# Layer A of a hybrid decoder step: decode rounds directly behind the prompt pass, sink scaling on Pool, output transposes behind the rounds

## The chip, the cores and the metric

The kernel runs on one core of a Trainium2 chip. The metric is the device time of one execution in microseconds; several executions are timed and the median is given. The engines are TensorE (PE), VectorE (DVE), ScalarE (ACT), Pool (GpSimd) and SyncE (SP), which here only issues DMAs. Each works through its own queue of instructions in order, and they are synchronised by semaphores that the program writes out by hand.

## The reference

One inference step of a decoder with two layers, in float32. It handles 512 tokens of one new prompt and 32 sample tokens (8 sequences of 4 new tokens). Each layer is a half-step SwiGLU FFN (1024 to 2816 to 1024), a token mixer, and a second FFN, each followed by a LayerNorm of `ALPHA*x + sublayer(x)`. Layer A's mixer is sliding-window attention (window 128, 16 query heads of 64, 4 key/value heads) with learned sinks; layer B's is dilated attention with three groups of heads. What matters here is layer A's mixer:

```
qkv = x @ w_qkv                                   # 1024 -> 1536
s   = q k^T * SCALE + bias(distance)              # prompt: a band of 128 keys; sample: 128 cached keys + own
p, lse = softmax(s)
o   = p v
y   = (o * sigmoid(lse - sink)) @ w_o             # 1024 -> 1024
```

For the prompt it runs over 512 tokens in blocks of 128; for each of the 8 sample sequences it runs over its cache of 128 rows and its new tokens. Both sets of outputs go through the same `w_o`.

## The kernel before

Activations lie with features on the partitions: `z`, `xh`, `xl` are 128 x 8 x 544 tiles (8 chunks of 128 features, 512 prompt and 32 sample tokens). Every large product is done in three passes of matmuls on values split in a high (`xh`, `wh`) and a low part (`xl`, `wl`): ScalarE casts a weight tile to its high part (`split`, L1219), VectorE subtracts to get the low part (L1486), and TensorE multiplies (`gemm`, L737, L739, L741), 272 columns at a time.

The program is a list of phases; each engine has its own function that walks the same list: up and down projections, `qkv`, `wo`. The order of the work within a phase is that in which each engine's function issues it. Behind `qkv[0]` every engine runs layer A's mixer core in three steps.

1. `attention(pass_a, ...)`: the prompt pass, 32 units (8 pairs of heads, 4 blocks of 128 tokens). TensorE computes scores (L916), VectorE adds the bias and takes the maximum (L1623, L1627), ScalarE exponentiates (L1344), TensorE transposes the probabilities (L926) and multiplies with the values (L939), VectorE copies the outputs into `sb_oa`, tokens on the partitions (L1632). It uses all banks of PSUM.
2. VectorE computes the sink gates (`weights(0)`, L1647 to L1656, with two exponentials on ScalarE, L1359, L1360) from the pass's maxima and sums and from the sinks, which it has put in place just before (L1798, L1799), and scales `sb_oa` with four products of 128x1024 (L1660). Then `outputs_a()`: for each of 8 pairs of heads TensorE transposes four 128x128 blocks into one of the two banks 6 and 7 (L955), ScalarE copies the bank to `xh` (L1365), VectorE writes the rest to `xl` (L1672).
3. `decode(0)`: Pool waits for `ot_v`, the last of those subtractions, clears and fills buffers (L1939 to L1951; among them the queries spread over a mask of head halves, `dqd`, L1965), and SyncE, which waits for Pool's `d_zero`, loads the sample tokens' values. The decode buffers lie at the addresses of the prompt pass's, which is why Pool waits. There are 8 rounds, one for each sequence. In round n TensorE computes scores (L1008; they need queries n, `d_qd`, and Pool is at most two sequences ahead of them, `d_sc`), VectorE makes the softmax input (L1714 to L1724, among it a copy of one column of sinks, L1719), ScalarE exponentiates (L1403), TensorE transposes (L1020, L1021), ScalarE copies (L1410, L1411), TensorE multiplies with the new and the cached values (L1033, L1045), and VectorE masks and sums the heads (L1739, L1746). The keys of round n+1 are transposed in round n (L988) and copied by ScalarE (L1397). At the end VectorE duplicates the outputs (L1767), TensorE transposes them into banks 0 and 1 (L1079), and ScalarE and VectorE write the 32 sample columns of `xh` and `xl` (L1433, L1775).

Then comes the output projection `wo[0]`: 8 tiles of `w_o` of 128 columns, each 8 chunks x 6 matmuls. Its first matmul waits for `d_tv`, the last write of step 3. The first tile's weights are split before the pass; those of the second are split behind step 3.

Of the kernel before, what the change touches and what calls it, by code (L numbers as in the profile page):

```python
# [108 lines left out]
def build(nc, t, o):  # L109
# [4 lines left out]
    with ExitStack() as ctx:  # L114
# [79 lines left out]
        with ExitStack() as outer:  # L194
# [13 lines left out]
            with ExitStack() as s:  # L208
                DA = decode_regime(s, "a", 1, KV_A, kv_a)
# [279 lines left out]
        FIRST_KS = 3  # L489

# [240 lines left out]
        def _(pe):  # L731
# [112 lines left out]
            def project_wo(ph, n):  # L844
# [3 lines left out]
                for i in range(6):  # L848
                    pe.wait_ge(wl_rdy, ph.u0 + i + 5)
                    acc_ready(ph, n, i)  # L850
                    if i == 1:
# [96 lines left out]
            def outputs_a():  # L948
                for b in range(NBLK):
                    pe.wait_ge(ow_rdy, b + 1)  # L950
                for p_ in range(PAIRS):
                    if p_ >= 2:
                        pe.wait_ge(ot_v, p_ - 1)
                    for b in range(NBLK):
                        mm = pe.transpose(bank[6 + p_ % 2][:, b * P:(b + 1) * P], RA["o"][0][:, b, p_ * P:(p_ + 1) * P], ident[:])  # L955
                    mm.then_inc(ot_done, 1)
# [11 lines left out]
            def decode(layer):  # L968
# [3 lines left out]
                if layer == 0:  # L972
                    pe.wait_ge(ot_v, PAIRS)
                else:
                    pe.wait_ge(ot_v, PAIRS + 8)
# [75 lines left out]
                for n in range(NS + 1):  # L1051
# [13 lines left out]
                    if G > 1:  # L1065
# [9 lines left out]
                        if n < NS:  # L1075
                            scores_(n, 2)
                pe.wait_ge(d_dup, layer + 1)
                for n in range(NS):
                    mm = pe.transpose(bank[n // 4][:, (n % 4) * P:(n % 4 + 1) * P], D["ot"][:, n * P:(n + 1) * P], ident[:])  # L1079
                mm.then_inc(d_fin, 1)  # L1080
                pe.wait_ge(d_tv, layer + 1)
# [18 lines left out]
            for ph in phases:  # L1100
# [10 lines left out]
                elif ph.kind == "qkv":  # L1111
                    qkv_run(ph, n_norm)
                    if ph is qkv[0]:
                        attention(pass_a, ph.run)
                        outputs_a()
# [87 lines left out]
        def own_columns(layer, x, i, h):  # L1203

            rows = slice(h * HD, (h + 1) * HD)
            v = bank[i][rows, :].rearrange("p (s j) -> p s j", j=32)[:, :, 0:HEADS]
# [7 lines left out]
        def _(act):  # L1214
# [147 lines left out]
            def outputs_a():  # L1362
                for p_ in range(PAIRS):
                    act.wait_ge(ot_done, p_ + 1)
                    act.copy(xh[:, p_, 0:SEQ], bank[6 + p_ % 2][:]).then_inc(ot_a, 1)  # L1365
# [18 lines left out]
            def decode(layer):  # L1384
# [27 lines left out]
                if G == 1:  # L1412
                    keep_keys(0, 0)
                for n in range(NS + 1):
# [12 lines left out]
                    if G == 1 and n + 1 < NS:  # L1427
                        keep_keys(n + 1, 0)
                act.wait_ge(d_fin, layer + 1)
# [4 lines left out]
                last.then_inc(d_ta, 1)  # L1434

# [13 lines left out]
            for ph in phases:  # L1449
                if ph.kind == "qkv":  # L1450
                    run(ph)
                    if ph is qkv[0]:
                        attention(pass_a, ph.run)
                        weights(0)
                        outputs_a()
# [23 lines left out]
        def _(dve):  # L1479
# [161 lines left out]
            def weights(k):  # L1641
# [15 lines left out]
                n = HEADS if k == 0 else PAIRS  # L1657
                for b in range(NBLK):
                    v = R["o"][y][:, b, :].rearrange("p (h d) -> p h d", d=HD)
                    dve.tensor_tensor(v, v, tt[1][:, b, :, None].to_broadcast([P, n, HD]), ALU.mult).then_inc(ow_rdy, 1)  # L1660
# [398 lines left out]
```

## Time and profile before

| | us |
|---|---|
| median of 3 runs | 2887.96 |
| lowest and highest run | 2885.44, 2889.24 |
| profiled execution: span (it has no other time of its own) | 2890.1 |
| TensorE busy | 2733.8 (95%) |
| VectorE, ScalarE, Pool busy | 1067.7, 807.7, 663.9 |
| layer A: last copy of the prompt pass ends, in the span | 598.6 |
| layer A: first matmul of the output projection, in the span | 651.1 |

All positions are microseconds from the start of the span. A busy TensorE is not TensorE at its peak: its clock has two levels, and `PEclk` is the granted clock as a share of 2.4 GHz (0.50 is 1.2 GHz). In a timeline row, the bracket at the end says how long the engine was idle before the row and which instruction ended that. A row can merge several instructions (`x4`).

### The profile page before, as it was taken

How to read it: one execution, taken by the hardware profiler on the slowest of the kernel's cores; microseconds unless marked ns; L12 is line 12 of the kernel's file. 1: busy time of each engine (PE TensorE's matmuls, PEld its weight loads, DVE VectorE, ACT ScalarE, POOL GpSimd, SP SyncE). 2: the span in 40 equal slices, each digit the busy share in tenths (PEclk: the TensorE clock that was granted, in tenths of full speed). 3: DMA queues.
4: the chain of work that ended last, by engine and by line, in shares of the span. 5: the costliest groups of instructions: out<-in, count | busy, mean ns of one | idle time of the engine just before them, and what ended most of it. 6: DMA issues, size and time to landing. Idle time of an engine off the chain costs nothing. (4 is left out here: it accounts for less than half of the span.)

```text
span 2890.1 us, 55378 instructions
## 1 busy us (share of the span) xinstructions
PE 2733.8 (95%) x22548; PEld 2607.1 (90%) x22548; DVE 1067.7 (37%) x1707; ACT 807.7 (28%) x1566; POOL 663.9 (23%) x705
## 2 busy tenths in 40 slices
PE   7999998969999998999998999999987998999998
PEld 6999998848999998999998899889986667999997
DVE  2222234555322225222235423544245444422224
ACT  3222212543222213222222422433243222322222
POOL 2222321013322132222321112111211113222231
PEclk9999998989999999999999999999998999999999
DMA  7776734103566654666532134222427993566641
GB/s 248 243 242 221 203 105 111 33 17 129 200 216 216 207 168 141 218 216 211 199 116 80 48 103 129 67 68 68 126 66 263 396 390 108 197 216 216 223 158 45
DMA packets 460502, 478.99 MB, mean 166 GB/s; under 512 B 55886, under 2 KB 433951, under 8 KB 456120
## 3 DMA queue, kind: packets, MB, share of 16 engines
q1 hardware_dynamic: 454880, 464.85, 48.7%
q0 software_dynamic: 5392, 11.67, 1.4%
q8 instruction: 125, 2.05, 0.3%
q14 instruction: 41, 0.34, 0.0%
q10 hardware_dynamic: 64, 0.08, 0.0%
HBM read 463.55 MB, written 198.59 MB: 229 GB/s over the span
## 5 line engine op out<-in xcount | busy, mean ns | idle before, releaser
L737 PE MATMUL bank<-sb_xh,sb_wl 128*128 128x272 f32 x4368 | 944.5, 293 | 52.2 <-DVE sb_wl L1486 27.3
L741 PE MATMUL bank<-sb_xh,sb_wh 128*128 128x272 f32 x4368 | 934.6, 291 | 0.0
L739 PE MATMUL bank<-sb_xl,sb_wh 128*128 128x272 f32 x4368 | 931.3, 290 | 0.0
L1486 DVE TENSOR_TENSOR sb_wl<-sb_raw,sb_wh 128x1024 fp32r<-128x1024 f32 (+1 forms) x337 | 470.4, 1396 | 927.5 <-ACT sb_wh L1219 919.2
L737 PEld LDWEIGHTS bank<-sb_xh,sb_wl 128*128 128x128 f32 x4368 | 705.0, 191 | 59.9 <-DVE sb_wl L1486 30.2
L739 PEld LDWEIGHTS bank<-sb_xl,sb_wh 128*128 128x128 f32 x4368 | 705.2, 191 | 0.6
L741 PEld LDWEIGHTS bank<-sb_xh,sb_wh 128*128 128x128 f32 x4368 | 700.1, 191 | 0.0
L1219 ACT CAST sb_wh<-sb_raw 128x1024 fp32r<-128x1024 f32 (+1 forms) x337 | 374.1, 1111 | 949.0 <-PE bank L741 926.2
L737 PE MATMUL bank<-sb_hh,sb_wl 128*128 128x272 f32 x1408 | 309.2, 291 | 0.0
L739 PE MATMUL bank<-sb_hl,sb_wh 128*128 128x272 f32 x1408 | 304.8, 287 | 0.0
L741 PE MATMUL bank<-sb_hh,sb_wh 128*128 128x272 f32 x1408 | 304.6, 287 | 0.0
L1871 POOL CAST sb_hh<-sb_h 128x544 f32 x88 | 129.3, 1469 | 746.6 <-DVE sb_h L1500 746.6
L739 PEld LDWEIGHTS bank<-sb_hl,sb_wh 128*128 128x128 f32 x1408 | 227.4, 188 | 0.3
L737 PEld LDWEIGHTS bank<-sb_hh,sb_wl 128*128 128x128 f32 x1408 | 225.7, 188 | 0.7
L741 PEld LDWEIGHTS bank<-sb_hh,sb_wh 128*128 128x128 f32 x1408 | 225.4, 188 | 0.0
L1500 DVE TENSOR_TENSOR sb_h<-sb_sil,bank 128x272 f32<-128x272 f32 x176 | 69.1, 434 | 271.9 <-PE bank L741 271.9
L1231 ACT ACTIVATE sb_sil<-bank 128x272 f32<-128x272 f32 x88 | 35.0, 398 | 432.9 <-PE bank L741 432.9
L1873 POOL TENSOR_TENSOR sb_hl<-sb_h,sb_hh 128x544 f32 x88 | 130.4, 1481 | 14.4 <-POOL sb_hh L1871 14.4
L1514 DVE SCALAR_TENSOR_TENSOR sb_z<-bank,sb_z 128x272 f32<-128x272 f32 x96 | 38.4, 437 | 224.4 <-PE bank L741 224.4
L1844 POOL TENSOR_TENSOR sb_z<-sb_z,sb_rstd 128x544 f32<-128x544 f32 x48 | 76.2, 1625 | 160.0 <-ACT sb_rstd L1238 160.0
L1858 POOL TENSOR_TENSOR sb_sil<-sb_sil,sb_z 128x544 f32<-128x544 f32 x28 | 38.1, 1361 | 236.4 <-DVE sb_z L1514 236.4
L1705 DVE COPY sb_dkTb<-bank 128x512 f32<-128x512 f32 x72 | 49.1, 690 | 85.6 <-PE bank L988 85.6
(257 smaller groups left out, 2282.1 us busy)
## 6 DMA issues: line engine op xcount, KB each, us to landing
out_state_b_s<-in_cache_b_kv SPq DMA_DIRECT2D x176, 704.0 KB, 6.3
sb_dkvb<-in_cache_b_kv SPq DMA_DIRECT2D x144, 512.0 KB, 10.3
sb_raw<-in_ffn_w_gate SPq DMA_DIRECT2D x88, 512.0 KB, 3.9
sb_raw<-in_ffn_w_up SPq DMA_DIRECT2D x88, 512.0 KB, 4.4
sb_raw<-in_ffn_w_down SPq DMA_DIRECT2D x64, 704.0 KB, 4.8
sb_raw<-in_attn_b_w_qkv SPq DMA_DIRECT2D x72, 512.0 KB, 3.8
out_state_b_s<-in_cache_b_kv SPq DMA_DIRECT2D x32, 1016.0 KB, 7.8
out_state_b_s<-in_cache_b_kv SPq DMA_DIRECT2D x44, 176.0 KB
```

The source lines that it names most:

```text
L737: pe.matmul(acc(s, h), third(hl, k) if slot == 2 else wl[slot][:, k, :], hi(k)[:, halves[h]], start=start and k == 0, stop=False)
L739: pe.matmul(acc(s, h), third(hh, k) if slot == 2 else wh[slot][:, k, :], lo(k)[:, halves[h]], start=False, stop=False)
L741: last = pe.matmul(acc(s, h), third(hh, k) if slot == 2 else wh[slot][:, k, :], hi(k)[:, halves[h]], start=False, stop=end)
L1219: act.copy(wh[j % 2][:, 0:ph.chunks, :], raw[j][:, 0:ph.chunks, :]).then_inc(wh_rdy, 1)
L1486: dve.tensor_tensor(wl[j % 2][:, 0:ph.chunks, :], raw[j][:, 0:ph.chunks, :], v.bitcast(F32), ALU.subtract).then_inc(wl_rdy, 1)
L1500: last = dve.tensor_tensor(h32[b][:, halves[h]], sil[b][:, halves[h]], acc(1, h), ALU.mult)
L1514: dve.scalar_tensor_tensor(v, acc(m % 2, h), 0.5 if down else 1.0, v, ALU.mult, ALU.add).then_inc(z_add[h], 1)
L1705: dve.tensor_copy(D["kT"][h.kT][:, h.first:h.first + h.chunks, 0:P], v).then_inc(d_kc[1], 1)
L1844: ins = pool.tensor_tensor(z[:, m, :], z[:, m, :], rstd[:], ALU.subtract)
L1858: pool.tensor_tensor(sil[0][:], z[:, 0, :] if m == 1 else sil[0][:], z[:, m, :], ALU.add).then_inc(s_add, 1)
L1871: pool.tensor_copy(hi, h32[b][:]).then_inc(hh_rdy, 1)
L1873: pool.tensor_tensor(lo, h32[b][:], hi.bitcast(F32), ALU.subtract).then_inc(hl_rdy, 1)
```

## The change

- The decode buffers of layer A get addresses of their own, beside those of the prompt pass (the inner `ExitStack` goes), and Pool no longer waits for the end of the pass or for `ot_v` before it prepares them.
- VectorE writes the sink constants before the pass. Behind the pass it computes the gates only; the four scalings move to Pool (`scale_heads`), one behind the queries of each of the sequences 1 to 4; the first waits for the gates (`cmb_v`, 7). ScalarE's two exponentials for the gates stand behind its copy of sequence 0's keys.
- `outputs_a` is no longer between the pass and the rounds. Pairs 0 to 3 are transposed behind the last round's value products, into banks 2, 3, 5, 7, pairs 4 to 7 behind the closing transposes, which go to banks 4 and 6. ScalarE and VectorE evict pairs 0 to 3 before and pairs 4 to 7 behind the 32 sample columns.
- The first tile of the output projection waits for `ot_v` chunk by chunk.

```diff
-            with ExitStack() as s:
                 DA = decode_regime(s, "a", 1, KV_A, kv_a)
+        TURN_BANKS, FIN_BANKS = (2, 3, 5, 7), (4, 6)
...
@@ TensorE: project_wo, outputs_a, decode
-                    if i == 1:
+                    if ph is wo[0] and i == 0:
+                        for k in range(KC):
+                            pe.wait_ge(ot_v, k + 1)
+                            mm = part(i, (0, 1), [k])
+                        mm.then_inc(mm_done, 1)
+                    elif i == 1:
...
+            def outputs_a(pairs):
+                for p_ in pairs:
+                    pe.wait_ge(ow_rdy, NBLK)
+                    if p_ >= len(TURN_BANKS):
+                        pe.wait_ge(ot_v, p_ - len(TURN_BANKS) + 1)
                     for b in range(NBLK):
-                        mm = pe.transpose(bank[6 + p_ % 2][:, b * P:(b + 1) * P], RA["o"][0][:, b, p_ * P:(p_ + 1) * P], ident[:])
+                        mm = pe.transpose(bank[TURN_BANKS[p_ % len(TURN_BANKS)]][:, b * P:(b + 1) * P],
+                                          RA["o"][0][:, b, p_ * P:(p_ + 1) * P], ident[:])
...
-                if layer == 0:
-                    pe.wait_ge(ot_v, PAIRS)
-                else:
+                if layer:
                     pe.wait_ge(ot_v, PAIRS + 8)
...
+                if layer == 0:
+                    outputs_a(range(4))
                 pe.wait_ge(d_dup, layer + 1)
                 for n in range(NS):
-                    mm = pe.transpose(bank[n // 4][:, (n % 4) * P:(n % 4 + 1) * P], D["ot"][:, n * P:(n + 1) * P], ident[:])
+                    mm = pe.transpose(bank[FIN_BANKS[n // 4]][:, (n % 4) * P:(n % 4 + 1) * P], D["ot"][:, n * P:(n + 1) * P], ident[:])
                 mm.then_inc(d_fin, 1)
+                if layer == 0:
+                    outputs_a(range(4, PAIRS))
...
@@ ScalarE: decode
                 if G == 1:
                     keep_keys(0, 0)
+                    weights(0)
...
+                if layer == 0:
+                    outputs_a(range(4))
                 act.wait_ge(d_fin, layer + 1)
...
                 last.then_inc(d_ta, 1)
+                if layer == 0:
+                    outputs_a(range(4, PAIRS))
...
@@ VectorE: weights, behind qkv[0] (decode has outputs_a at the same two places as ScalarE's)
-                for b in range(NBLK):
+                for b in range(NBLK if k else 0):
...
-                        attention(pass_a, ph.run)
                         mo = RA["mo"][0]
+                        dve.wait_ge(bias_ld, BIAS_LD[0])
                         for b in range(NBLK):
                             dve.tensor_scalar(mo[:, b, 0, :], RA["sink"][:], -1.0, None, ALU.mult)
                         dve.memset(mo[:, :, 1, :], 1.0).then_inc(sink_rdy, 1)
+                        attention(pass_a, ph.run)
...
                         weights(0)
-                        outputs_a()
                         decode(0)
@@ Pool
+            def scale_heads(b):
+                if b == 0:
+                    pool.wait_ge(cmb_v, 7)
+                v = RA["o"][0][:, b, :].rearrange("p (h d) -> p h d", d=HD)
+                pool.tensor_tensor(v, v, RA["t"][1][:, b, :, None].to_broadcast([P, HEADS, HD]), ALU.mult).then_inc(ow_rdy, 1)
...
-                pool.wait_ge(pv_done, ps.u0 + ps.units + 2)
+                if layer:
+                    pool.wait_ge(pv_done, ps.u0 + ps.units + 2)
...
-                if layer == 0:
-                    pool.wait_ge(ot_v, PAIRS)
...
                         last.then_inc(d_qd, 1)
+                        if layer == 0 and 1 <= n <= NBLK:
+                            scale_heads(n - 1)
```

## Rows read from the trace of the kernel before

**Rows 1.** The page: busy times, and a group of instructions with what ended its idleness.

```profile
PE 2733.8 (95%) x22548; PEld 2607.1 (90%) x22548; DVE 1067.7 (37%) x1707; ACT 807.7 (28%) x1566; POOL 663.9 (23%) x705
...
L1219 ACT CAST sb_wh<-sb_raw 128x1024 fp32r<-128x1024 f32 (+1 forms) x337 | 374.1, 1111 | 949.0 <-PE bank L741 926.2
```

**Rows 2.** Windows: length, busy PE, PEld, DVE, ACT, POOL, clock, DMA share, GB/s.

```profile
532.00:598.60 66.60, 63.65 (x464) 49.87 (x464) 47.75 (x130) 48.02 (x161) 1.20 (x3) 0.95 0.01 4
598.60:606.60 8.00, 0.00 (x0) 0.00 (x0) 7.14 (x18) 0.40 (x2) 0.00 (x0) 0.80 0.00 0
606.60:617.10 10.50, 6.74 (x32) 5.17 (x32) 5.34 (x8) 4.59 (x8) 0.00 (x0) 0.66 0.00 0
617.10:621.20 4.10, 0.69 (x2) 0.29 (x2) 0.00 (x0) 0.37 (x1) 3.56 (x12) 0.50 0.12 40
621.20:644.80 23.60, 20.34 (x286) 11.25 (x286) 13.71 (x54) 9.39 (x39) 3.68 (x15) 0.87 0.15 45
644.80:651.10 6.30, 1.09 (x8) 0.86 (x8) 3.26 (x7) 2.52 (x5) 0.00 (x0) 0.74 0.00 0
651.10:658.70 7.60, 7.57 (x48) 7.57 (x49) 1.23 (x1) 0.00 (x0) 0.00 (x0) 0.77 0.24 69
```

**Rows 3.** Timeline behind the prompt pass: start, duration, engine, line, operation, idle before.

```profile
598.32 0.29 DVE L1632 COPY sb_oa<-bank 128x128 f32<-128x128 f32 x1 [0.65 <-PE bank L939]
...
599.80 0.26 ACT L1359 ACTIVATE sb_ta<-sb_ta 128x64 f32<-128x64 f32 x1 [2.73 <-DVE sb_ta L1649]
...
601.93 4.63 DVE L1660 TENSOR_TENSOR sb_oa<-sb_oa,sb_ta 128x1024 f32<-128x1024 f32 x4
...
617.35 0.31 POOL L1939 MEMSET sb_dvna<- 128x256 f32 x1 [84.15 <-DVE sb_xl L1672]
...
621.24 1.30 PE L1008 MATMUL bank<-sb_dkTa,sb_dqda 128*32 128x160 f32 x16 [3.42 <-POOL sb_dqda L1965]
...
622.70 0.29 DVE L1714 SCALAR_TENSOR_TENSOR sb_dsma<-bank,sb_dbca 128x128 f32<-128x128 f32 x1 [5.62 <-PE bank L1008]
...
623.71 1.29 PE L1008 MATMUL bank<-sb_dkTa,sb_dqda 128*32 128x160 f32 x16 [0.55 <-ACT sb_dkTa L1397]
```

**Rows 4.** Timeline of the decode rounds, TensorE.

```profile
627.60 0.72 PE L1008 MATMUL bank<-sb_dkTa,sb_dqda 128*32 128x160 f32 x16
...
628.52 0.38 PE L988 MATMUL bank<-sb_ident,sb_dkva 128*128 128x128 f32 x2
...
630.07 0.73 PE L1008 MATMUL bank<-sb_dkTa,sb_dqda 128*32 128x160 f32 x16
```

**Rows 5.** Timeline of the last round and the closing.

```profile
644.16 0.61 PE L1045 MATMUL bank<-sb_dkva,sb_dpTa 128*32 128x256 f32 x8
...
646.80 1.09 PE L1079 MATMUL bank<-sb_ident,sb_dota 128*128 128x128 f32 x8 [2.02 <-DVE sb_dota L1767]
...
647.93 1.51 ACT L1433 CAST sb_xh<-bank 64x128 fp32r<-64x128 f32 x4 [4.27 <-PE bank L1079]
...
649.54 1.54 DVE L1775 TENSOR_TENSOR sb_xl<-bank,sb_xh 64x128 fp32r<-64x128 f32 x4 [2.79 <-ACT sb_xh L1433]
...
651.13 0.82 PE L737 MATMUL bank<-sb_xh,sb_wl 128*128 128x272 f32 x2 [3.24 <-DVE sb_xl L1775]
```

**Rows 6.** Instructions of one line: count, minimum/median/maximum ns, first and last start, shapes.

```profile
L1858 POOL TENSOR_TENSOR sb_sil<-sb_sil,sb_z x28: 1337/1363/1372, 351.9 to 2849.1; 128x544 f32<-128x544 f32 x28
...
L1862 POOL TENSOR_TENSOR sb_sil<-sb_sil,sb_sqb x28: 1347/2741/2753, 353.2 to 2850.4; 128x544 f32<-128x544 f32 x28
...
L1965 POOL TENSOR_TENSOR sb_dqda<-sb_dqTa,sb_half_rows x16: 249/254/258, 620.7 to 636.1; 128x32 f32<-128x32 f32 x16
...
L1514 DVE SCALAR_TENSOR_TENSOR sb_z<-bank,sb_z x96: 429/441/443, 316.5 to 2867.5; 128x272 f32<-128x272 f32 x96
```

**Rows 7.** Timeline at the start of the prompt pass.

```profile
532.47 0.49 DVE L1623 SCALAR_TENSOR_TENSOR sb_sta<-bank,sb_biasa 128x128 f32<-128x128 f32 x2 [1.68 <-issue]
```

**Rows 8.** TensorE's window in the rounds: busy, clock, DMA share.

```profile
626.60:646.70 20.10, 15.67 (x248) 0.98 0.16 45
```

More of the change, by code:

```diff
@@ L946, in attention @@
                 pe.wait_ge(oev_done, end + 2)
-            def outputs_a():
-                for b in range(NBLK):
[L950 to L953, printed above, removed]
+            def outputs_a(pairs):
[3 more added lines that the diff above has]
+                        pe.wait_ge(ot_v, p_ - len(TURN_BANKS) + 1)
                     for b in range(NBLK):
-                        mm = pe.transpose(bank[6 + p_ % 2][:, b * P:(b + 1) * P], RA["o"][0][:, b, p_ * P:(p_ + 1) * P], ident[:])
+                        mm = pe.transpose(bank[TURN_BANKS[p_ % len(TURN_BANKS)]][:, b * P:(b + 1) * P],
+                                          RA["o"][0][:, b, p_ * P:(p_ + 1) * P], ident[:])
                     mm.then_inc(ot_done, 1)
@@ L1205, in own_columns @@
             rows = slice(h * HD, (h + 1) * HD)
-            v = bank[i][rows, :].rearrange("p (s j) -> p s j", j=32)[:, :, 0:HEADS]
+            v = bank[FIN_BANKS[i]][rows, :].rearrange("p (s j) -> p s j", j=32)[:, :, 0:HEADS]
             dst = x[rows, :, SEQ + HEADS * i:SEQ + HEADS * (i + 1)]
@@ L1360, in weights, with outputs_a @@
                 act.activation(R["t"][2][:], R["t"][2][:], ACT.Exp).then_inc(cmb_a, 1)
-            def outputs_a():
-                for p_ in range(PAIRS):
+            def outputs_a(pairs):
+                for p_ in pairs:
                     act.wait_ge(ot_done, p_ + 1)
-                    act.copy(xh[:, p_, 0:SEQ], bank[6 + p_ % 2][:]).then_inc(ot_a, 1)
+                    act.copy(xh[:, p_, 0:SEQ], bank[TURN_BANKS[p_ % len(TURN_BANKS)]][:]).then_inc(ot_a, 1)
             def keep_high(r):
@@ L1453, in _ @@
                         attention(pass_a, ph.run)
-                        weights(0)
-                        outputs_a()
                         decode(0)
@@ L1656, in weights @@
                 step(dve.tensor_tensor(tt[1][:], tt[1][:], tt[3][:], ALU.mult))
-                n = HEADS if k == 0 else PAIRS
-                for b in range(NBLK):
+                for b in range(NBLK if k else 0):
                     v = R["o"][y][:, b, :].rearrange("p (h d) -> p h d", d=HD)
-                    dve.tensor_tensor(v, v, tt[1][:, b, :, None].to_broadcast([P, n, HD]), ALU.mult).then_inc(ow_rdy, 1)
+                    dve.tensor_tensor(v, v, tt[1][:, b, :, None].to_broadcast([P, PAIRS, HD]), ALU.mult).then_inc(ow_rdy, 1)
             def group_weights(r, y):
@@ L1667, in group_weights, with outputs_a @@
                 weights(1 + 2 * r + y)
-            def outputs_a():
-                for p_ in range(PAIRS):
+            def outputs_a(pairs):
+                for p_ in pairs:
                     dve.wait_ge(ot_a, p_ + 1)
-                    dve.tensor_tensor(xl[:, p_, 0:SEQ], bank[6 + p_ % 2][:], xh[:, p_, 0:SEQ].bitcast(F32), ALU.subtract).then_inc(ot_v, 1)
+                    dve.tensor_tensor(xl[:, p_, 0:SEQ], bank[TURN_BANKS[p_ % len(TURN_BANKS)]][:], xh[:, p_, 0:SEQ].bitcast(F32), ALU.subtract).then_inc(ot_v, 1)
             def keep_low(r):
@@ L1768, in decode @@
                                 D["oc"][:, :, None, :].to_broadcast([P, NS, 2, HD])).then_inc(d_dup, 1)
+                if layer == 0:
+                    outputs_a(range(4))
                 dve.wait_ge(d_fin, layer + 1)
@@ L1776, in decode @@
                 last.then_inc(d_tv, 1)
+                if layer == 0:
+                    outputs_a(range(4, PAIRS))
             dve.memset(tab[NUM_BUCKETS:NUM_BUCKETS + 1, :], 1.0).then_inc(setup, 1)
@@ L1803, in _ @@
                         weights(0)
-                        outputs_a()
                         decode(0)
```

## The prediction

> **What bounds the kernel now.** I read the page's busy line first. TensorE is busy 95% of the span, and the splitting casts on ScalarE spend 926 of their 949 us of idle time waiting for it [rows 1], so nearly everywhere the time is TensorE's, and work removed elsewhere is worth nothing. The change touches one stretch, the end of layer A's mixer, so the whole-kernel view decides nothing; the page's chain of waits covers only some 27% of the span and does not reach back there. Next I cut the stretch into windows [rows 2]: TensorE is busy 0 of 8.0 us (weights and sink scaling), 6.74 of 10.5 us (output transposes), 0.69 of 4.1 us (Pool's preparation), 20.34 of 23.6 us (rounds), 1.09 of 6.3 us (closing). Here the time is a serial chain over engines, to be followed in the timeline, from the last output copy, which ends at 598.61, to the first matmul of the output projection at 651.13: 52.5 us [rows 3 to 5].
>
> **The change, part by part.** Times are those of the profiled execution. The page has only its span, 2890.1 us and no end-to-end time of its own; that is 2.1 us (0.07%) above the median of the three runs, 2887.96, so I take differences from the trace and subtract them from the median.
>
> (a) *Start of the rounds.* Today VectorE's first softmax step of decode (L1714) starts at 622.70, which is 24.1 us after 598.61 [rows 3]. In between lie the four scalings (4.63), the output transposes with their two evictions per pair (10.5), Pool's memsets and copies, which begin only at 617.35, and the first scores at 621.24. All of that leaves this path. The buffers no longer overlay those of the prompt pass and the wait for its end is gone, so Pool does its 4 us of preparation during the pass. What is late next is VectorE's small weight chain. The sink constants move ahead of the pass (below), so it starts at about 598.65 instead of 599.02 and its third step ends at 599.4 instead of 599.77. ScalarE, however, first copies the keys of sequence 0: two transposes on TensorE (0.38 at full clock [rows 4]) from 598.7, a 0.37 us copy [rows 2], done about 599.65. Its exponentials then start 0.15 us ahead of today's 599.80, and VectorE, whose tail from there to the scaling takes 2.1 us today, is free at about 601.75. TensorE's first scores are done by then (start 599.9, 0.73 us at full clock). First softmax step: 601.75 for 622.70, **-20.95**.
>
> (b) *First rounds at full clock.* Today from 622.70 to the third scores at 627.60 takes 4.90 us, because TensorE came out of the stretch at 0.50, that is 1.2 GHz; sixteen score matmuls take 1.30 there and 0.73 later [rows 3, 4]. The steady interval is 2.47 (627.60 to 630.07). Laid out with the short durations, the same chain is: softmax step and exponential 1.45, two probability transposes, two copies and both value products 2.2, so scores number three at about 605.4, 3.65 us after the first step: **-1.25**. It loses all of this if the clock falls after the pass.
>
> (c) *Sink scaling on Pool.* Four products of 128x1024, one behind each queries product of sequences 1 to 4; behind them in Pool's queue wait the queries of sequences 2 to 5, and TensorE's scores wait for those. The trace has no Pool product of this size. Neighbours: 1363 ns for 544 elements from two full operands, 254 ns for 32 with repeated operands [rows 6]. In proportion to the first, 1024 elements are 2.57 us. Lower bound: VectorE's 1220 ns for the same product [rows 3]; upper: 5.2 us, from Pool's 2753 ns for 544 in the slow samples of the form whose median is 2741 [rows 6]. A line through both neighbours (a fixed cost, then 2.17 ns an element) gives 2.41. I take 2.57, the nearest in size. Pool starts at 601.85 and needs 2.57 + 2 x 0.25 = 3.07 per sequence: the queries of sequences 2 to 5 are ready at 604.9, 608.0, 611.1 and 614.1. The scores alone would come at 605.4 and then every 2.47 us, the last of these at 612.8. Held by Pool, with 0.1 for the handover, it is at 614.2: **+1.4**. At 1.2 us a product it would be 0; at 5.2 it is 601.85 + 4 x 5.7 + 0.1 - 612.8 = +11.9.
> The Trainium skill's "GPSIMD Engine Reference", section on side-by-side cycle accounting, gives 4497 ns for a Pool add of 2048 fp32 elements; half of that, 2.25 us as an estimate, would make this hold-up 601.85 + 4 x 2.75 + 0.1 - 612.8 = +0.2, and the sum 1.2 us smaller than mine. The line through both rows stands nearer to it than my value does.
>
> (d) *Output transposes behind the rounds.* TensorE has 2.0 us between its last value product (end 644.77) and the closing transposes, waiting for VectorE's mask, sum and copy [rows 5]. Sixteen transposes of pairs 0 to 3 go there: eight take 1.09, sixteen about 2.0, so the closing ones slip by 0.1 at most. ScalarE copies each pair in 0.55 (4.59 for eight [rows 2]) and is done by +3.0 after 644.77, its closing casts start at +3.16 today. VectorE's four subtractions (0.65 each, from 5.34 for eight) fill +2.0 to +4.6, where it waits today until +4.77 for those casts. Pairs 4 to 7: TensorE transposes them up to +5.3, ScalarE ends at +7.0, VectorE at +8.9. The projection's first tile now waits per 128 rows: rows 0 to 3 are there at +6.4 as today and occupy TensorE for 3 us, so rows 4 to 7 (+7.0, +7.6, +8.3, +8.9) come in time. The weights of tile 1, split behind them on both engines, are ready at +10.2; TensorE wants them at +12.4. All hidden; **+0.1**.
>
> (e) *Clock of the first projection tile.* Its 48 matmuls take 7.6 us today at a clock of 0.77, coming out of 3.1 us of idleness [rows 2]. With TensorE transposing until +5.3 the idle time before it is about 1.1 us; at full clock 48 x 0.126 = 6.05: **-1.5**.
>
> (f) *Sink constants ahead of the pass:* 0.5 us on VectorE, in the 1.68 us it idles before its first bias step [rows 7]. Zero; if that gap were shorter, at most +0.5. The transfers that start earlier (the new values, then four cache tiles as their places come free) fall into a stretch with a DMA share of 0.01 [rows 2]. Nothing.
>
> Sum: -20.95 - 1.25 + 1.4 + 0.1 - 1.5 = -22.2. From the projection on TensorE is the bound again, so the shift reaches the end. 2887.96 - 22.2 = **2865.8 us**.
>
> **Rivals.**
> *R1, one copy of VectorE's blocks behind Pool.* In each round VectorE copies one column from SBUF to SBUF (L1719). If it could not run beside a Pool product, each of the first four would end with the product, the fourth at 613.6 instead of 609.1, so 4.5 us later, of which 1.4 are in my sum: -19.1, 2868.9. Against it: beside Pool, VectorE's steps with one operand in PSUM keep 429 to 443 ns [rows 6]; but Pool's sum of two SBUF tiles doubles from 1347 to 2741 ns where VectorE works in SBUF too, so something is shared.
> Trainium skill, "SBUF — State Buffer", section "Who interferes with whom": the second port pair is exclusive, a VectorE copy within SBUF in the two-port mode fully blocks against a Pool instruction, one with a PSUM operand does not. By this rule R1's time follows, if a one-element copy enters that mode. The doubling above agrees with it for two SBUF inputs; no row shows the one-element case.
>
> *R2, TensorE stays cold.* Its first 5 us after the pass have large holes, and held by Pool the rounds keep it busy 0.86 x 2.47/3.07 = 0.69. The stage of output transposes, busy 0.64, ran at 0.66 [rows 2]. If all rounds ran at 1.2 GHz, like the one from the second to the third scores (3.9 for 2.47 [rows 3, 4]), (b) is lost, six further rounds cost 1.4 each, and Pool's hold-up vanishes in them: -20.95 + 8.4 + 0.1 - 1.5 = -13.9, 2874.0; with a cold projection tile 2875.5. Cold only at the beginning, the sum is -20.95 + 0.2 + 0.1 - 1.5 = -22.1, since Pool's queries are then in time: almost the forecast. Against it: 0.98 over 20 us of rounds [rows 8].
>
> *R3, slow Pool product.* At 5.2 us each (c) is +11.9: -11.7, 2876.3. It needs VectorE working two SBUF operands all the time, and in the rounds it has one or none.
>
> *R4, slower than before.* The same mechanism at another size: Pool paces rounds 2 to 5. All of the gain, 23.6 without (c), is used up when four products delay by that much: 4(x + 0.5) = 10.85 + 23.6, x = 8.1 us, 3.2 times my value and above the upper bound. With x = 9 it is 27.2 - 23.6 = +3.6, 2891.6. Only an operand repeated along 64 elements costing Pool far more than a read one would do it.
>
> *R5, the cover is not there:* Pool's preparation is still late (a DMA receipt it waits for), and the rounds start 4 us later than I say, today's length of it: 2869.8.
>
> **How the numbers follow.** Forecast 0.70, a cold beginning in it; R1 0.12; R2 0.08; R3 0.03; R4 0.01; R5 0.03; something downstream giving back most of it 0.03. The forecast's own range is 2862 to 2868: (c) down to 0, and 2 us either way for a median of runs that lie between 2885.44 and 2889.24. The range that should hold 8 times in 10 takes in R1 and R5 and goes towards R2: 2860 to 2873. A measurement of this kernel tells 0.2% (5.8 us) from nothing; every case but R4 and part of the last is beyond that: faster 0.96, same 0.03, slower 0.01.
>
> **What would show it.** Right: L1714 first at 601 to 602; Pool's memsets inside the pass; the scaling lines on Pool at 2.3 to 2.8 us; scores intervals near 2.5, the held ones near 3.0; the first projection matmul near 628.5 and a clock near 1.0 there. Wrong: rounds at 0.5 clock (R2); L1724 starting only when a Pool product ends (R1); Pool products above 4 us (R3); idle time ahead of L737 in the first projection tile, waiting for the late pairs, against (d).

## The result, and the profile after

The changed kernel takes 2867.04 us, the median of 5 runs (2866.48 to 2868.93), against 2889.24 for the kernel before in the same comparison: a ratio of 0.9919 (0.9908 to 0.9929), or 22.2 us less. The forecast was 2865.8 us, 22.2 us less than before. The interval of the ratio stands for 20.5 to 26.6 us, so the agreement to a tenth is chance. In a later comparison the same kernel took 2866.94 us against 2891.16, ratio 0.9916 (0.9903 to 0.9929). Single runs of it lie between 2862.99 and 2869.5. The profiled execution took 2866.48 us and its span is 2864.7 us.

The page's busy line hardly moves against [rows 1]: Pool has 7.7 us more in four instructions more, VectorE 5.4 us less in four less, TensorE 9.8 us less with the same 22548 matmuls. It does the same work at a higher mean granted clock, 0.980 for 0.973; 6.9 of the 9.8 us lie in the stretch shown below.

```profile
PE 2724.0 (95%) x22548; PEld 2599.5 (91%) x22548; DVE 1062.3 (37%) x1703; ACT 806.7 (28%) x1566; POOL 671.6 (23%) x709
```

The same windows as in [rows 2], now cut at 596.72, where this execution's last output copy ends. Columns: length, busy PE, PEld, DVE, ACT, POOL, clock, DMA share, GB/s.

```profile
596.70:599.80 3.10, 1.53 (x20) 0.86 (x20) 2.16 (x9) 1.04 (x4) 0.00 (x0) 1.00 0.12 42
599.80:620.30 20.50, 16.96 (x269) 9.68 (x269) 13.72 (x54) 8.97 (x38) 10.57 (x17) 1.00 0.17 51
620.30:626.70 6.40, 5.03 (x44) 4.25 (x40) 5.67 (x11) 5.19 (x12) 0.00 (x0) 1.00 0.00 1
626.70:633.00 6.30, 6.24 (x49) 6.24 (x50) 3.62 (x6) 1.38 (x2) 0.00 (x0) 1.00 0.11 29
```

Five windows have become three, ahead of the projection's first tile. The 22.6 us with weights, scaling, output transposes and Pool's preparation are 3.1 us; the rounds take 20.5 for 23.6 (the 23.6 hold the first scores, 1.5 us, which are in the window before them now); the closing keeps its length (6.4 for 6.3) but TensorE works 5.03 us of it instead of 1.09; the projection's first tile takes 6.3 for 7.6. Every window is at a granted clock of 1.00.

Since every part sits in this stretch, one measure serves for all kernels: microseconds behind the end of the prompt pass's last output copy. "Third" is the softmax step of the third sequence. The last column is the clock up to the first step, from there to the third, on to the first projection matmul, and in the projection's first tile.

| kernel | first softmax step | third | first projection matmul | its first tile done | clock |
|---|---|---|---|---|---|
| before | 24.09 | 30.36 | 52.52 | 60.39 | .67 .63 .92 .78 |
| after | 3.11 | 7.77 | 30.04 | 36.36 | 1.00 1.00 1.00 1.00 |
| after, second profile | 3.10 | 8.75 | 31.00 | 37.33 | 1.00 .70 1.00 1.00 |

The stretch is 24.0 us shorter (23.1 in the second profile), and what follows it in the span is the same: 2231.1 us before, 2231.6 after. The spans differ by 25.4 (2890.1 and 2864.7): another 1.9 us lie ahead of the stretch, where the prompt pass ends at 596.72 for 598.61. Over all profiles of this case this end lies anywhere between 593.1 and 598.6, so it is no effect of the change.

Now the rows that answer to [rows 3], VectorE first: start, duration, engine, line, operation, idle before.

```profile
596.43 0.29 DVE L1641 COPY sb_oa<-bank 128x128 f32<-128x128 f32 x1 [0.65 <-PE bank L944]
...
599.57 0.22 DVE L1665 TENSOR_TENSOR sb_ta<-sb_ta 128x64 f32<-128x64 f32 x1
599.83 0.29 DVE L1722 SCALAR_TENSOR_TENSOR sb_dsma<-bank,sb_dbca 128x128 f32<-128x128 f32 x1
600.13 0.14 DVE L1727 COPY sb_dsma<-sb_dsnka 128x1 f32<-128x1 f32 x1
```

The first softmax step (L1722, L1714 before) follows the last gate without idleness: VectorE is what is late now, by its small chain, as forecast. TensorE's first scores have ended by then, and the next rows show it in the rounds (the scores' line is L1011, L1008 before).

```profile
597.94 0.75 PE L1011 MATMUL bank<-sb_dkTa,sb_dqda 128*32 128x160 f32 x16 [0.55 <-ACT sb_dkTa L1403]
...
600.27 0.75 PE L1011 MATMUL bank<-sb_dkTa,sb_dqda 128*32 128x160 f32 x16 [1.21 <-DVE sb_dsma L1724]
...
603.13 0.73 PE L1011 MATMUL bank<-sb_dkTa,sb_dqda 128*32 128x160 f32 x16
```

Pool's timeline, with the moved preparation and the products:

```profile
533.20 0.31 POOL L1957 MEMSET sb_dvna<- 128x256 f32 x1 [2.02 <-DMA out_state_a_p<-sb_va]
...
599.87 1.90 POOL L1942 TENSOR_TENSOR sb_oa<-sb_oa,sb_ta 128x1024 f32<-128x1024 f32 x1 [62.45 <-DVE sb_ta L1665]
601.73 0.46 POOL L1983 TENSOR_TENSOR sb_dqda<-sb_dqTa,sb_half_rows 128x32 f32<-128x32 f32 x2
602.15 1.90 POOL L1942 TENSOR_TENSOR sb_oa<-sb_oa,sb_ta 128x1024 f32<-128x1024 f32 x1
...
606.71 1.90 POOL L1942 TENSOR_TENSOR sb_oa<-sb_oa,sb_ta 128x1024 f32<-128x1024 f32 x1
608.57 0.90 POOL L1983 TENSOR_TENSOR sb_dqda<-sb_dqTa,sb_half_rows 128x32 f32<-128x32 f32 x4
```

The preparation starts 64 us ahead of the first scores (597.94), which need it. A product takes 1.90 us and the next one starts 2.28 after it (599.87 to 602.15), less than a round's 2.48: Pool holds nothing up. Last, the closing, against [rows 5]:

```profile
619.71 0.61 PE L1048 MATMUL bank<-sb_dkva,sb_dpTa 128*32 128x256 f32 x8
620.25 1.97 PE L959 MATMUL bank<-sb_ident,sb_oa 128*128 128x128 f32 x16
622.38 1.09 PE L1084 MATMUL bank<-sb_ident,sb_dota 128*128 128x128 f32 x8 [0.16 <-DVE sb_dota L1775]
623.30 2.18 PE L959 MATMUL bank<-sb_ident,sb_oa 128*128 128x128 f32 x16
...
626.76 0.52 PE L737 MATMUL bank<-sb_xh,sb_wl 128*128 128x272 f32 x2 [1.28 <-DVE sb_xl L1785]
```

TensorE fills the 2.02 us before the closing transposes with sixteen others and the 3.24 us behind them with another sixteen; 1.28 us of idleness are left before the projection. From the last value product's end to the first projection matmul it is 6.44 us, 6.36 before.

### The profile page after: what moved, and what is told of

The parts are those of the page before. It is cut to its first block and busy times, and to the rows that moved or that the text cites. A ratio compares the mean times of both kernels' runs of the same rounds, so it can differ in the third digit from the quotient of the medians.

```text
span 2864.7 us, 55381 instructions
## 1 busy us (share of the span) xinstructions
PE 2724.0 (95%) x22548; PEld 2599.5 (91%) x22548; DVE 1062.3 (37%) x1703; ACT 806.7 (28%) x1566; POOL 671.6 (23%) x709
```

## The experiments

Ten runs. The theory is the prediction's list of parts (a) to (f); the rivals are its R1 to R5. The questions: what is each part worth alone; is Pool's pacing the mechanism it was said to be although it costs nothing here; what does the clock give and take; and can the closing be used further.

**Pool's preparation early, nothing else.** From the kernel before:

```diff
-            with ExitStack() as s:
                 DA = decode_regime(s, "a", 1, KV_A, kv_a)
...
-                pool.wait_ge(pv_done, ps.u0 + ps.units + 2)
+                if layer:
+                    pool.wait_ge(pv_done, ps.u0 + ps.units + 2)
...
-                if layer == 0:
-                    pool.wait_ge(ot_v, PAIRS)
```

> The kernel before with one part of the change: layer A's decode buffers have addresses of their own and Pool prepares them during the prompt pass; scaling and output transposes stay where they were. My theory (serial chain, each stage worth its own length): behind the output transposes only the key transposes (0.69), ScalarE's copy (0.37) and the first scores are left, so the first scores start 2.8 us earlier than at 621.24: 2.8 us faster than the kernel before, and the order of the other parts is unchanged. Rival 1: the whole 4.1 us window of Pool's preparation goes: 4.1 us. Rival 2: the stage is hidden or given back later: 0.

Measured: 2889.84 us, ratio 0.9997 (0.9988 to 1.0005). The interval runs from 3.5 us less to 1.4 us more, so the times can tell the expected 2.8 us neither from nothing nor from the whole; the trace has to decide. In the trace the first scores do come 19.69 us behind the pass instead of 22.63, the 2.9 us that the theory names. But the first tile is done at 59.76 for 60.39: 0.6 of them are left. What takes them back is in TensorE's rows of the first rounds and of the closing, here from a second profile of this kernel (stage end 59.61):

> The kernel before with Pool's preparation early, one more profile. In its first one the first scores came 2.9 us earlier, but the rounds began at clock 0.50 and the stage (last copy to the end of the first projection tile) was only 0.6 us shorter, 59.8 for 60.4. Theory: what the granted clock does in the rounds differs between executions, so this profile gives 57.5 to 60; rival: the clock always takes the gain back, and it is 59.8 again.

```profile
615.45 1.29 PE L1007 MATMUL bank<-sb_dkTa,sb_dqda 128*32 128x160 f32 x16 [0.55 <-ACT sb_dkTa L1396]
617.91 1.29 PE L1007 MATMUL bank<-sb_dkTa,sb_dqda 128*32 128x160 f32 x16 [0.55 <-ACT sb_dkTa L1396]
622.09 1.29 PE L1007 MATMUL bank<-sb_dkTa,sb_dqda 128*32 128x160 f32 x16
625.39 0.73 PE L1007 MATMUL bank<-sb_dkTa,sb_dqda 128*32 128x160 f32 x16
...
642.13 1.97 PE L1078 MATMUL bank<-sb_ident,sb_dota 128*128 128x128 f32 x8 [2.02 <-DVE sb_dota L1766]
```

Windows of the same profile, TensorE alone: length, busy, clock, DMA share, GB/s.

```profile
615.00:624.30 9.30, 8.17 (x74) 0.51 0.19 52
624.30:627.00 2.70, 2.24 (x38) 1.00 0.60 173
```

Three rounds of scores run at half clock (1.29 us each) where before there are two [rows 3, 4], and the intervals are 4.18 and 3.30 us for 3.89 and 2.47. That gives back 1.1 us. Another 0.9 go in the closing transposes, which take 1.97 us at half clock where they take 1.09 before, behind the same 2.02 us of idleness [rows 5], and 0.3 in the projection's first tile. Both profiles of this kernel show all three (clock 0.50 from the first to the third step and in the closing), and both profiles with the rounds as they were, of the kernel before and of the one with idle transposes below, show two slow rounds and closing transposes of 1.09 and 1.20 us. The second profile was expected to differ from the first, with the stretch between 57.5 and 60 us; at 59.61 it repeats it, as the rival on record had it. Its single further time, 2888.56 us, is in line. So this edit by itself moves work earlier and the low clock lasts longer: of 2.9 us gained on the chain, 2.3 are given back by TensorE's clock. Why the clock stays low for longer here isn't shown. Rival R2's mechanism is real; in the full change it costs nothing in one profile and 1.0 us in the other.

**The scaling back on VectorE, ahead of the rounds; all else as changed.**

```diff
-                for b in range(NBLK if k else 0):
+                for b in range(NBLK):
...
-                        if layer == 0 and 1 <= n <= NBLK:
-                            scale_heads(n - 1)
```

> The changed kernel with the four sink scalings back on VectorE, ahead of its first softmax step. Theory: they stand on the serial chain with 4 x 1.165 = 4.7 us, so 4.7 us slower than the changed kernel (about 2871.7, 17.5 below the kernel before); and TensorE then has an idle gap of some 6 us behind its first scores, so its clock may fall to 0.5 for the first rounds, up to 1.3 us more. Rival: Pool's products held the rounds up as I predicted (+1.4), so moving them back costs only 3.3 us.

Measured: 2873.68 us, ratio 0.9943 (0.9932 to 0.9955), and in a repeat 2876.45 us, 0.9949 (0.9935 to 0.9962).

> The same kernel without the additional transposes, beside it on the same chip: 43.0 us for the stage, clock 0.50 from the first to the third softmax step.

Both profiles end the stretch at 43.0 (42.98 and 43.06) for 36.36: the scaling on VectorE costs 6.6 us. 4.55 of them are its own length on the chain (first softmax step at 7.66 for 3.11). The other 2.1 us, more than the 1.3 that the expectation allowed, are by TensorE's rows of the repeat in the clock: scores number one have been done long before, then TensorE idles for 5.75 us, and the next scores take 1.29 us.

```profile
605.28 1.29 PE L1011 MATMUL bank<-sb_dkTa,sb_dqda 128*32 128x160 f32 x16 [5.75 <-DVE sb_dsma L1724]
```

**The same, with the gap filled.** To show that the 2.1 us are the clock's, 48 transposes of a finished tile into a free bank are put behind the first scores; nothing reads them.

```diff
+                            if n == 0:
+                                for x in range(48):
+                                    pe.transpose(bank[7][:, (x % 4) * P:(x % 4 + 1) * P], RA["q"][0][:, x // 8, (x % 4) * P:(x % 4 + 1) * P], ident[:])
```

> The changed kernel with the sink scalings on VectorE, as in the run before of that kind (its gap of 5.75 us behind TensorE's first scores, clock 0.50 until the third scores, last copy to the end of the first projection tile 43.0 us against 36.4), and in addition 48 transposes on TensorE into an unused bank in that gap. Theory: of the 6.6 us, 4.6 are VectorE's scalings on the chain and 2.0 the low clock of the first rounds that the gap brings; with TensorE at work in the gap the first rounds take 1.26 to 1.6, 3.4 and 2.48 us, and the stage ends at 41.0 us: some 2 us faster than without the transposes. Rival: the rounds are slow behind the gap for another reason (late keys, Pool, VectorE's order): 43.0 as before.

Measured: 2869.98 us, ratio 0.9929 (0.9915 to 0.9942), with the repeat above at 2876.45 in the same comparison: 6.5 us faster with 48 useless instructions more. TensorE's rows:

```profile
600.11 5.46 PE L1060 MATMUL bank<-sb_ident,sb_qa 128*128 128x128 f32 x48
...
606.34 0.75 PE L1011 MATMUL bank<-sb_dkTa,sb_dqda 128*32 128x160 f32 x16 [0.55 <-DVE sb_dsma L1727]
```

The scores take 0.75 us, and the first tile is done at 40.91: 2.15 us before the repeat's 43.06 and 4.55 behind the changed kernel's 36.36. So the split is shown: 4.55 for work on the chain, 2.1 for the clock. The times differ by more than the stretch does (6.5 for 2.15). Where the other 4 us lie isn't settled; the two ratios' intervals, about 4 us either way, allow them to be nothing.

**Pool's product doubled and tripled.** One or two further products of the same size per sequence, into places that nothing reads, so that Pool needs more than a round for each sequence. The edit is that of the doubled product; the tripled one has `range(2)`.

```diff
...
+                for x in range(1):
+                    pool.tensor_tensor(spare[x], v, RA["t"][1][:, b, :, None].to_broadcast([P, HEADS, HD]), ALU.mult)
                 pool.tensor_tensor(v, v, RA["t"][1][:, b, :, None].to_broadcast([P, HEADS, HD]), ALU.mult).then_inc(ow_rdy, 1)
```

> The changed kernel with each of Pool's four scaling products done twice (the additional one into a spare tile). Theory: Pool's cycle per sequence goes from 2.28 to 4.14 us, above TensorE's 2.49, so Pool paces sequences 2 to 5: queries of sequence 5 ready at 599.9 + 4 x 4.14 = 616.4 where the scores want them at 610.6, 5.8 us slower than the changed kernel (about 2873). Rival: the rounds do not wait for Pool (it is ahead by two sequences): 0.

> The same with three products in place of one. Theory: cycle 6.0 us, queries of sequence 5 at 623.9, 13.3 us slower than the changed kernel (about 2880.5), the second step 7.5 us after the first 5.8, and each further product another 7.5, which puts the point at which the whole gain is gone at four products in place of one. If TensorE's clock falls to 0.5 in these stretched rounds, up to 3 us more (rival: the clock decides before Pool does).

Measured, doubled: 2872.85 us, ratio 0.9938 (0.9923 to 0.9952), 5.8 us above the changed kernel's median (5.5 by the two ratios, as they were in different comparisons), the first tile done at 43.97, 7.6 us later. Tripled: 2882.51 us, 0.9975 (0.9965 to 0.9986), 15.5 us above (16.2 by the ratios), first tile done at 51.13, 14.8 later. Pool's timeline with two products per sequence:

```profile
603.73 1.90 POOL L1945 TENSOR_TENSOR sb_qa<-sb_oa,sb_ta 128x1024 f32<-128x1024 f32 x1
605.59 1.90 POOL L1946 TENSOR_TENSOR sb_oa<-sb_oa,sb_ta 128x1024 f32<-128x1024 f32 x1
607.45 0.46 POOL L1987 TENSOR_TENSOR sb_dqda<-sb_dqTa,sb_half_rows 128x32 f32<-128x32 f32 x2
```

A sequence takes Pool 1.86 + 1.86 + 0.42 = 4.14 us from start to start. TensorE's scores of the same kernel:

```profile
608.01 0.75 PE L1011 MATMUL bank<-sb_dkTa,sb_dqda 128*32 128x160 f32 x16 [1.45 <-issue]
...
612.15 0.75 PE L1011 MATMUL bank<-sb_dkTa,sb_dqda 128*32 128x160 f32 x16 [1.45 <-issue]
...
616.29 0.75 PE L1011 MATMUL bank<-sb_dkTa,sb_dqda 128*32 128x160 f32 x16 [1.45 <-issue]
```

They come every 4.14 us, to a hundredth Pool's pace, and those of sequence 5, the last that Pool's products hold, start 19.85 us behind the pass for 13.87: 6.0 us late, where 5.8 were expected. "issue" in the bracket only says that the view finds no releaser; the equality of the two paces, and the idleness's growth with the number of products, name Pool. With three products the softmax steps come 5.5 to 6.6 us apart in the held rounds, and the clock falls as well. Windows of TensorE in that kernel:

```profile
605.00:613.00 8.00, 5.27 (x56) 0.59 0.28 81
613.00:619.00 6.00, 4.27 (x38) 0.50 0.00 0
```

With three, the scores of sequence 5 are 13.45 us late (13.3 expected), and 1.3 us more go to slow rounds behind them. With two, the clock is 0.62 from 617.00 to 621.00, and the two intervals behind sequence 5's scores are 3.33 and 3.27 us: 1.6 us more, which makes the 7.6 of the stretch. The medians' 5.8 us fit Pool's part alone, but they don't resolve a difference of 1.6.

This is part (c)'s mechanism, and R4's. Pool starts its first product 3.15 us behind the pass, and both delays (cycles of 4.14 and 6.0 us) fit one sum: 3.15 + four cycles + 0.14 for the handover - 13.87. By it, as an estimate, the cost is zero up to a cycle of 2.64 us, a product of 2.2, and four times the excess beyond; the margin is wider than a round's 2.48 because Pool begins ahead. In a long loop it would be the round's 2.48 - 0.42 = 2.06 us. At 5.6 us of products per sequence the change still gains; R4's turning point of 8.1 was not tried, and the low clock would bring it nearer.

**The clock of the projection's first tile.** From the kernel before, 24 transposes of the tile that has just been transposed, put behind the closing ones, where TensorE is idle.

```diff
                 mm.then_inc(d_fin, 1)
+                if layer == 0:
+                    for _ in range(6):
+                        for x in range(4):
+                            pe.transpose(bank[7][:, x * P:(x + 1) * P], D["ot"][:, x * P:(x + 1) * P], ident[:])
```

> The kernel before, with 24 additional transposes on TensorE into an unused bank behind its closing transposes, where it otherwise waits 3.2 us for the sample columns; nothing else is changed. Theory: the first projection tile costs 7.6 us there only because TensorE comes out of that gap at 0.50; kept at work it does the 48 matmuls in 6.0 to 6.1 us at a clock of 1.0, 1.5 us less, 0.05% of the kernel, which the trace shows and the times hardly can. Rival: the granted clock falls all the same, or the first tile is slow for another reason (weights, late operands): no change in the tile.

Measured: 2891.90 us, ratio 1.0006 (0.9997 to 1.0014). The tile did run at full clock. Windows, TensorE alone, of the filler and of the tile:

```profile
642.20:646.20 4.00, 4.00 (x24) 0.60 0.00 0
646.20:652.50 6.30, 6.30 (x53) 1.00 0.29 86
```

The tile takes 6.3 us for 7.9, as forecast, so the step is shown in the trace. But the filler itself ran at 0.60, so its 24 transposes took 4.39 us instead of the 2.7 I had meant, ended 1 us behind VectorE's last write, and delayed the projection's start by 0.6 us (53.10 for 52.52). A net 1.0 us in the stretch, which the times can't tell from nothing. In the changed kernel the transposes that do the warming are needed anyway.

**The changed kernel again**, in the comparison with the kernels on the clock:

> The changed kernel again, beside the others on the same chip: 2867 within 1.5 us, and its stage from the last output copy to the first projection matmul 30.0 us as in its first profile.

Measured: 2866.94 us. Its profile differs from the first in one thing. Windows of TensorE behind the pass, which ends at 593.95 here:

```profile
597.00:599.00 2.00, 1.51 (x18) 0.68 0.21 66
599.00:602.70 3.70, 3.50 (x40) 0.71 0.05 12
602.70:607.00 4.30, 3.80 (x69) 1.00 0.58 178
```

In this execution the clock fell in the first rounds, though the engine had done the same as in the first profile, and the stretch is 0.97 us longer. So part (b) differs from one execution to the next, between -1.6 and -0.6.

**Half of the output transposes inside the rounds.** The experiments say that the rounds have idle time on every engine, and the closing is now the one stretch where all wait. Pairs 0 to 3 move into rounds 4 to 7, one each on TensorE, while ScalarE and VectorE evict each pair one and two steps later; pairs 4 to 7 all go ahead of the closing; and the projection's first tile runs its first 272 columns, which hold prompt tokens only, before it waits for the sample tokens' (`d_tv`).

```diff
-        TURN_BANKS, FIN_BANKS = (2, 3, 5, 7), (4, 6)
+        TURN_BANKS, FIN_BANKS = (7, 0, 1, 2, 3, 7, 5, 2), (4, 6)
+        TURN_WAIT = {5: 1, 7: 4}
+        IN_ROUND = 4
...
-                        for k in range(KC):
-                            pe.wait_ge(ot_v, k + 1)
-                            mm = part(i, (0, 1), [k])
+                        for h in (0, 1):
+                            if h:
+                                pe.wait_ge(d_tv, 1)
+                            for k in range(KC):
+                                pe.wait_ge(ot_v, max(k + 1, 2))
+                                mm = part(i, (h,), [k])
...
+                    if G == 1 and 0 <= n - IN_ROUND < 4:
+                        outputs_a([n - IN_ROUND])
...
-                    outputs_a(range(4))
+                    outputs_a(range(4, PAIRS))
```

> A version meant to beat the changed kernel: the output transposes and evictions of pairs 0 to 3 go into the rounds of sequences 4 to 7, in the engines' idle times there; pairs 4 to 7 all go behind the last round and ahead of the sample columns; and the first projection tile does its first 272 columns, which hold no sample token, before it waits for the sample columns. Theory: the rounds get 0.2 us longer each where a pair is transposed (0.45 us of transposes in a 0.28 us gap), 0.8 in all; behind them the first projection matmul starts 2.6 us earlier and the tile ends 2.3 us earlier than in the changed kernel: 2864.7. Rival: VectorE, with 2.1 of 2.49 us busy in a round, cannot take 0.62 us more and becomes the pace: rounds 0.5 longer each, and the gain is gone (2866 to 2867).

Measured: 2863.38 us, ratio 0.9905 (0.989 to 0.9919), beside 2866.94 for the changed kernel in the same comparison: 3.6 us by the medians, with intervals that overlap, so the times alone don't show a gain. The stretch ends at 34.69. Its first rounds were cold, as in the second profile of the changed kernel (first step 3.11 and third 8.75 in both), so that one is its partner: 37.33 - 34.69 = 2.6 us less. TensorE's rows of the closing:

```profile
618.51 1.97 PE L964 MATMUL bank<-sb_ident,sb_oa 128*128 128x128 f32 x16
...
621.49 0.37 PE L739 MATMUL bank<-sb_xh,sb_wl 128*128 128x272 f32 x1
...
625.13 0.39 PE L739 MATMUL bank<-sb_xh,sb_wl 128*128 128x272 f32 x1 [0.39 <-DVE sb_xl L1795]
```

The projection starts 3.0 us after the last rounds' transposes start, instead of 6.5, and loses 0.39 us on the way when its second half waits for the sample columns. The rounds pay almost nothing for their extra work (2.51 to 2.57 us for 2.48), though VectorE is now nearly full in them. Windows from the scores of sequence 5 to the end of the last value product, all engines, of this kernel:

```profile
608.67:618.60 9.93, 9.26 (x141) 5.65 (x134) 9.06 (x28) 5.79 (x22) 0.96 (x3) 1.00 0.03 9
```

and of the changed kernel:

```profile
610.60:620.30 9.70, 8.05 (x129) 4.27 (x121) 6.62 (x24) 3.97 (x18) 0.97 (x3) 1.00 0.04 11
```

It has the lowest median of this case, and little more of this kind fits: VectorE works 9.06 of 9.93 us, where it worked 6.62 of 9.70.

The whole ladder, by the end of the projection's first tile and by the time. The times are of four comparisons, in which the kernel before had 2889.24, 2891.48, 2891.16 and 2890.50.

| kernel | stretch ends | us |
|---|---|---|
| before | 60.39 | 2889.24 to 2891.48 |
| preparation early | 59.76, 59.61 | 2889.84 |
| all but Pool's scaling | 42.98, 43.06 | 2873.68, 2876.45 |
| the same, gap filled | 40.91 | 2869.98 |
| tripled products | 51.13 | 2882.51 |
| doubled products | 43.97 | 2872.85 |
| changed kernel | 36.36, 37.33 | 2867.04, 2866.94 |
| half of the transposes in the rounds | 34.69 | 2863.38 |

## Why the prediction was right, step by step

The sum said -22.2, the times say -22.2 and -24.2, the stretch -24.0 and -23.1. The prediction was right; one term of it, (c), was too large by 1.4 us, and the others were within 0.4 us where the clock stayed. With the terms as measured the sum is the stretch's -24.0, so the first comparison's -22.2 meets the forecast to a tenth by luck.

(a) *Start of the rounds*, -20.95: the first softmax step is 3.11 us behind the pass where the steps gave 3.14, and 24.09 before, so -20.98. The reason is the one given: VectorE's gates are what is late. How much of it is owed to which edit, the ladder shows: the preparation alone is worth 2.9 us on the chain and at most 0.8 at the end of the stretch; moving the output transposes takes off about 16.6 (59.6 to 43.0), with what the clock gives back in the rounds, the closing and the first tile by it; the scaling on Pool the last 6.6.

(b) *First rounds at full clock*, -1.25: from the first step to the third scores it took 3.30 us (599.83 to 603.13) for 4.90, so -1.60, in one execution, and about 1.0 us less of a gain in the other, where the clock fell. The term stands between the two. The prediction held a cold beginning to be almost free, since Pool's queries would then be in time; as Pool holds up nothing anyway, it costs 1 us.

(c) *Sink scaling on Pool*, +1.4: this is the term that was mis-sized. The product took 1.90 us and not 2.57, Pool's cycle is 2.28 us and not 3.07, and the hold-up is 0. The bounds, 1.2 to 5.2 us, held it; scaling the nearest row in proportion was wrong. That row (1363 ns for 544 elements, [rows 6]) reads two full operands, while this product's second operand is one value repeated over 64 elements. The line through the two neighbours, 2.41, mixes the two kinds and is off as well. A line through the two rows with repeated operands (254 ns for 32 elements, 1902 for 1024) would put 544 elements at 1.10 us, an estimate, against the 1.36 of full operands. That points at the kind of operand, but no run has both kinds at one size, so it isn't shown. The mechanism is right: with the cycle at 4.14 us the intervals are 4.14, and the sum's own formula, fed with that cycle, gives 5.7 us, against 6.0 in the scores of sequence 5; the stretch's 7.6 have 1.6 of clock in them.
The Trainium skill's "GPSIMD Engine Reference", section on side-by-side cycle accounting, led to 2.25 us as an estimate, and so to a hold-up of 0.2. The trace's 1.90 us is nearer to that than to my value, and below both.

(d) *Output transposes behind the rounds*, +0.1: 6.44 for 6.36 us between the last value product and the projection. The projection's tile shows no wait for the late pairs: it is done 6.32 us after its start. Hidden, as said.

(e) *Clock of the first projection tile*, -1.5: 6.32 for 7.87 us, at a clock of 1.00 (these go to the end of the last matmul, the prediction's 6.05 and 7.6 to the start of it, 0.3 earlier; the difference is the same); TensorE's idleness before it was 1.28 us where the steps had about 1.1. The run with idle transposes in the kernel before gave the same 6.3 us for the tile, with nothing else of the change: it is the clock.

(f) *Sink constants*, 0: VectorE still idles 1.64 us before its first bias step (530.79), 1.68 before [rows 7].

R1, the copy held by Pool: refuted. The copy at 600.13 runs 0.14 us, 0.30 us after the step ahead of it, while Pool's product is in flight from 599.87 to 601.77, and over the eight rounds the line takes 140 to 145 ns:

```profile
L1727 DVE COPY sb_dsma<-sb_dsnka x8: 140/142/145, 600.1 to 617.2; 128x1 f32<-128x1 f32 x8
```

The rule of the Trainium skill that R1 leaned on ("SBUF — State Buffer", section "Who interferes with whom") is therefore not at work for a copy of one element per partition. Whether a longer copy would be blocked was not tried.

R2, TensorE cold throughout: not in either profile of the changed kernel, yet its mechanism took back 2.3 of the 2.9 us of the early preparation by itself, and 2.1 us of the kernel without Pool's scaling. R3 and R4 fail on the product's length, 1.90 us. R5 fails on Pool's first memset, at 533.20.

What stays open: the 1.9 us by which the prompt pass ended earlier in the profile, with no change in its instructions, why the clock fell behind the pass in one execution of the changed kernel and not in the other, and why it lasts longer at its low level when only Pool's preparation is early.

## What to carry to other kernels

Where the page says that one engine is busy 95% of the time, look for the stretch where it isn't: 52 us of serial handovers gave 22 us here, without an instruction of TensorE's less. In such a stretch price a move twice, once on the chain and once at the clock that it leaves behind: 2.9 us gained on the chain were worth 0.6 when TensorE's clock then stayed at half for longer, and 48 useless transposes in a hole were worth 2.1 us. An engine that takes over work in a loop costs nothing as long as its cycle stays under the loop's interval, so the number to know is that margin (2.06 us here in the long run, 2.2 for the four products). The row to size the work by should have the same kinds of operands as well as a near number of elements; a near number alone gave 2.57 us for 1.90.

## What the runs showed of the hardware that was not expected

- Pool's product of 1024 elements with a second operand repeated along 64 took 1902 ns in all four instances, or 1.86 ns an element; its product of 544 elements from two full operands takes 2.5 ns an element (1363 ns, [rows 6]). In the kernels with two and three products it stayed within 1897 to 1906 ns, with VectorE at work beside it.
- The same instructions behind the same dense work had a granted clock of 1.00 in one execution and of 0.68 to 0.71 for 5.7 us in another, where no gap of TensorE since the pass was longer than 1.2 us.
- In the kernel before with idle transposes added, TensorE's clock was 0.60 over 4.0 us in which 24 added transposes ran without a gap, behind 2.02 us of idleness and the eight closing ones; it was 1.00 in the window behind. A filler has to be sized at the low clock, too.
